# A two-layer hybrid encoder step: bias-table stores moved into down runs, the first block and the norms' statistics rearranged

**Profiler page.** One profiled execution on the slowest core, in us unless ns is written; L12 is line 12 of the kernel. 1 busy time (PEld: TensorE's weight loads), 2 busy tenths in 40 slices (PEclk: granted clock), 3 DMA queues, 4 the chain that ended last, 5 costly groups with the idle time before them and its releaser, 6 DMA issues.

```text
span 2221.7 us, 38949 instructions
## 1 busy us (share of the span) xinstructions
PE 2112.8 (95%) x16308; PEld 2031.5 (91%) x16308; DVE 1415.6 (64%) x1983; ACT 953.6 (43%) x1481; POOL 296.3 (13%) x262
## 2 busy tenths in 40 slices
PE   4995999999999899999989999999999999999996
PEld 4995899998878899999989999999977899999996
DVE  5763668635444876847797775874544488586674
ACT  5532435323344453525454452532334545263450
POOL 1002000410101400000230000032010041000005
PEclk8998899999999999999999999999999999999998
DMA  6546545222312364636535563622231045464532
GB/s 170 153 125 160 139 116 139 86 89 67 111 59 74 114 162 118 167 113 163 142 100 149 141 178 98 167 86 79 77 120 50 30 138 151 120 170 133 140 108 69
DMA packets 99454, 265.10 MB, mean 119 GB/s; under 512 B 16336, under 2 KB 16384, under 8 KB 99280
## 3 DMA queue, kind: packets, MB, share of 16 engines
q1 hardware_dynamic: 75152, 200.65, 27.3%
q0 software_dynamic: 24128, 61.97, 14.5%
HBM read 255.28 MB, written 11.44 MB: 120 GB/s over the span
## 4 chain that ended last, share of the span: by engine, by line
PE 85%; DVE 6%; DMA 3%; issue 3%; ACT 2%; POOL 1%; SPq 0%; DVEq 0%; ACTq 0%
PE pu L679 26%; PE pu L757 19%; PE px L757 19%; PE px L679 11%; PE px L927 2%; PE px L896 2%; DMA raw<-in_down 2%; DMA raw_y<-in_gate_up 1%; PE px L907 1%; DVE wl L1353 1%; DVE zl L1426 1%; PE px L878 1%; PE px L872 1%; PE px L804 1%; PE pu L706 0%
## 5 line engine op out<-in xcount | busy, mean ns | idle before, releaser
L1022 ACT ACTIVATE wh<-raw 128x1024 fp32r<-128x1024 f32 (+1 forms) x116 | 118.1, 1018 | 328.9 <-PE pu L679 221.6
L679 PE MATMUL pu<-zh,wh 128*128 128x272 f32 x1056 | 235.7, 305 | 2.5 <-DVE wl L1353 1.5
L574 POOL DMA_DIRECT2D raw_y<-in_gate_up x88 | 76.9, 879 | 1187.3 <-DMA raw_y<-in_gate_up 1169.9
L679 PE MATMUL pu<-zl,wh 128*128 128x272 f32 x1056 | 219.3, 289 | 0.0
L679 PE MATMUL pu<-zh,wl 128*128 128x272 f32 x1056 | 219.3, 289 | 0.0
L1353 DVE TENSOR_TENSOR wl<-raw,wh 128x1024 fp32r<-128x1024 f32 (+2 forms) x140 | 171.0, 1221 | 40.3 <-ACT wh L1022 30.8
L679 PEld LDWEIGHTS pu<-zh,wh 128*128 128x128 f32 x1056 | 165.4, 191 | 10.1 <-issue 3.7
L679 PEld LDWEIGHTS pu<-zl,wh 128*128 128x128 f32 x1056 | 167.2, 190 | 0.0
L679 PEld LDWEIGHTS pu<-zh,wl 128*128 128x128 f32 x1056 | 166.6, 190 | 0.0
L1370 DVE TENSOR_TENSOR wl<-raw,wh 128x1024 fp32r<-128x1024 f32 x88 | 110.1, 1252 | 61.3 <-ACT wh L1041 60.4
L1041 ACT ACTIVATE wh<-raw 128x1024 fp32r<-128x1024 f32 x88 | 93.2, 1060 | 113.4 <-PE pu L757 40.2
(11 more groups left out here) (276 smaller groups left out, 6634.4 us busy)
## 6 DMA issues: line engine op xcount, KB each, us to landing
raw<-in_gate_up SPq DMA_DIRECT2D x88, 512.0 KB, 4.5
raw_y<-in_gate_up SPq DMA_DIRECT2D x88, 512.0 KB, 3.9
raw_y<-in_gate_up POOLq DMA_DIRECT2D x88, 512.0 KB, 5.6
raw<-in_down SPq DMA_DIRECT2D x64, 512.0 KB, 3.7
raw<-in_w_in SPq DMA_DIRECT2D x50, 512.0 KB, 3.4
raw_q<-in_gate_up SPq DMA_DIRECT2D x88, 256.0 KB, 3.8
raw<-in_down SPq DMA_DIRECT2D x32, 384.0 KB, 3.3
raw<-in_w_out SPq DMA_DIRECT2D x16, 512.0 KB, 3.5
```

The lines of the kernel that those rows point to most:

```text
L574: pool.dma_start(raw_y[b % 2][:, :, :], gate_up[layer, i, mat, 1].rearrange("p (t c) -> p t c", t=2), accum_op=ALU.add).then_inc(y_summed[ ...
L679: mm = pe.matmul(out[:, a, 0:HALF], w[slot][:, k * P:(k + 1) * P], z[:, k, a * HALF:(a + 1) * HALF], start=(first and n == 0), stop=(last ...
L1022: act.activation(unit_hi[slot][0:rows, 0:columns], raw_of(("unit", U))[0:rows, 0:columns], ACT.Copy)\
```

**Old kernel.**

| | us |
|---|---|
| median of 3 runs (2223.72 to 2224.43) | 2223.93 |
| the profiled execution, its own time | 2223.62 |
| its span, first to last instruction | 2221.7 |
| TensorE (PE) busy | 2112.8 |
| VectorE (DVE) busy | 1415.6 |
| ScalarE (ACT) busy | 953.6 |
| GpSimd (POOL) busy | 296.3 |

**Computes.**

```python
x = x + 0.5 * swiglu(rmsnorm(x, norm_ffn1), wg1, wu1, wd1)     # 1024 -> 2816 -> 1024
x = x + merge(gla(z), chunk_band_attention(z)) @ w_out         # z = rmsnorm(x) @ w_in
x = x + 0.5 * swiglu(rmsnorm(x, norm_ffn2), wg2, wu2, wd2)
...
rmsnorm(x, g) = x * rsqrt(mean(x * x) + eps) * g
swiglu(h)     = (silu(h @ wg) * (h @ wu)) @ wd
```

**Patch.** It does this:
- SP's first loads: raw of block 0 two places earlier, y of block 0 four places earlier, ahead of x tiles 2, 6, 3 and 7.
- POOL: the extended table is stored behind the first two accumulates. The eight stores go out in pairs, behind the accumulates of blocks 7 and 15 of FFNs 0 and 1. Each layer waits only for its own four. POOL leaves out the last square of each later norm, and its addition (`SQ_STEPS`).
- ACT squares that last tile into sil (`last_square`), and PE's `stats` adds it with two more matmuls. The statistics of norms 0, 2, 3 and 5 go to the banks C and D of block 1 instead of B and C, so PE's wait for the root moves from the start of block 1 to s1. The root is taken in two halves.
- At the end of a group, the split of the third down weight moves behind a22's copy on ACT and behind `hidden_lo` on DVE.
- `stage` waits for its two tiles one by one. The first block's splits, sums and squares stand in another order on ACT and DVE. Before FFN 1 and 3, `v_sums` stands behind out unit 4 instead of 5, and the second `t_split` behind the last sum of x.

```diff
+SQ_STEPS = 2 * KT - 3
...
-            return px[0] if n == 1 or norm == 3 * DEPTH else sides(2 * layer + n // 2, 0)[1][0]
+            if n == 1 or norm == 3 * DEPTH:
+                return [px[0][:, a, 0:HALF] for a in range(2)]
+            return [half[:, 1, 0:HALF] for half in sides(2 * layer + n // 2, 0)[1]]
...
             for n, k in enumerate(PAIRED[1:]):
-                if n == 3:
+                if n == 1:
                     sp.dma_start(raw[0][:, :], gate_up1[0, 0, 0, 0]).then_inc(raw_loaded[0], 16)
                 sp.dma_start(x[:, k, :], x_rows[:, k, :]).then_inc(x_loaded[k], 16)
+                if n == 2:
+                    sp.dma_start(raw_y[0][:, :, :], gate_up1[0, 0, 0, :, :, 0:SUB].rearrange("t p c -> p t c"))\
+                        .then_inc(y_loaded[0], 16)
...
-            def squares(norm, order, before_last=None):
-
-                base = (norm - 1) * (2 * KT - 1)
-                for n, m in enumerate(order):
+            def squares(norm, order):
+
+                base = (norm - 1) * SQ_STEPS
+                for n, m in enumerate(order[:-1]):
                     pool.wait_ge(x_summed, x_sum(norm, n))
-                    if n == KT - 1 and before_last:
-                        pool.wait_ge(zt_lo, before_last)
...
+            def ffn_sums(f, gate_up):
+                for n in range(2, BLOCKS):
+                    sums(f * BLOCKS + n, gate_up)
+                    if f < 2 and n in (2 * GROUPS[1][0] + 1, 2 * GROUPS[2][0] + 1):
+                        skews(f * B_HEADS + (0 if n < 2 * GROUPS[2][0] else 4))
 
             for b in range(2):
                 sums(b, gate_up1)
-            ffn_sums(0, gate_up1, 2, BLOCKS // 2)
             pool.wait_ge(ext_made, 2)
             pool.dma_start(ext_dram, ext[:, :]).then_inc(ext_stored, 16)
             pool.wait_ge(ext_stored, 16)
-            for n in range(0, DEPTH * B_HEADS, 2):
-
-                l, h = n // B_HEADS, n % B_HEADS
-                src = bass.AP(ext_dram.tensor, n * EXT + P - 1, [[EXT, 2], [-1, P], [1, BAND]])
-                pool.dma_start(skew[l, h:h + 2], src).then_inc(skew_stored, 16)
+
+            def skews(n0):
+
+                for n in (n0, n0 + 2):
+                    l, h = n // B_HEADS, n % B_HEADS
+                    src = bass.AP(ext_dram.tensor, n * EXT + P - 1, [[EXT, 2], [-1, P], [1, BAND]])
+                    pool.dma_start(skew[l, h:h + 2], src).then_inc(skew_stored, 16)
...
                 squares(3 * layer + 1, STRAIGHT)
+                pool.wait_ge(x_summed, x_sum(3 * layer + 1, KT - 1))
...
-                pool.wait_ge(skew_stored, 8 * DEPTH * B_HEADS)
+                pool.wait_ge(skew_stored, 8 * B_HEADS * (layer + 1))
...
-                squares = [sq_acc[:, :]] if norm else first_squares
+                squares = [sq_acc[:, :], sil[:, :]] if norm else first_squares
                 for a in range(2):
                     for n, sq in enumerate(squares):
-                        if norm == 0 and a == 0:
-                            pe.wait_ge(sq_made, n + 1)
-                        mm = pe.matmul(sums_in(norm)[:, a, 0:HALF], ones[:, :], sq[:, a * HALF:(a + 1) * HALF],
+                        if a == 0 and sq is not squares[0] or norm == 0:
+                            pe.wait_ge(sq_made, KT + norm if norm else n + 1)
+                        mm = pe.matmul(sums_in(norm)[a], ones[:, :], sq[:, a * HALF:(a + 1) * HALF],
...
-                if i == 0 and mat == 1:
-                    pe.wait_ge(rms_ready, f // 2 * 3 + f % 2 * 2 + 1)
                 for p, kk in FIRST_ORDER if first else IN_ORDER:
...
                     if kk == 0:
+                        if i == 0 and mat == 1 and p == "s1":
+                            pe.wait_ge(rms_ready, 2 * (f // 2 * 3 + f % 2 * 2) + 2)
...
+            def last_square(m):
+                act.activation(sil[:, :], x[:, m, :], ACT.Square).then_inc(sq_made, 1)
...
                     run_split(b, 1)
-                    run_split(b, 2)
                 if b % BLOCKS == 0:
                     rms_of(b // BLOCKS // 2 * 3 + b // BLOCKS % 2 * 2)
                 copy_out(b, "a22", part[:, 1, 0, :])
                 if after is not None:
                     q_split(after)
                 else:
+                    run_split(b, 2)
                     block_end(b)
...
             stage(0, 2, gain)
+            t_split(0, 0)
+            stage(0, 3, gain)
             b_split(0, 2)
-            stage(0, 3, gain)
+            t_split(0, 1)
             b_split(0, 3)
+            square(0)
             y_split(0)
-            t_split(0, 0)
-            t_split(0, 1)
+            square(1)
+            t_split(0, 2)
+            square(2)
+            square(3)
             v_split(0)
-            t_split(0, 2)
             t_split(0, 3)
             q_split(0)
-            for k in range(KT):
-                act.activation(first_squares[k], x[:, k, :], ACT.Square).then_inc(sq_made, 1)
+            for k in range(4, KT):
+                square(k)
...
                 v_split(b)
+                last_square(PAIRED[-1])
                 act.wait_ge(unit_done, U + (OUT + KT + 2))
...
                 block_end(b)
                 if after is None:
                     hidden_lo(b)
+                    run_split(b, 2)
...
                     if n == 7:
                         t_split(f, 0)
-                        t_split(f, 1)
...
-                    elif n == 5:
+                    elif n == 4:
                         v_sums(b)
                     elif n == 6:
                         x_split(b)
+                    if n == 7:
+                        t_split(f, 1)
```

More of the change, by code:

```diff
@@ L487, in side_loads @@
                     sp.wait_ge(v_made, b - 1)
-                sp.dma_start(raw_y[b % 2][:, :, :], w[:, :, 0:SUB].rearrange("t p c -> p t c")).then_inc(y_loaded[b % 2], 16)
+                if b:
+                    sp.dma_start(raw_y[b % 2][:, :, :], w[:, :, 0:SUB].rearrange("t p c -> p t c"))\
+                        .then_inc(y_loaded[b % 2], 16)
                 if b >= 2:
@@ L575, in sums @@
                                accum_op=ALU.add).then_inc(y_summed[b % 2], 16)
-            def ffn_sums(f, gate_up, first, end):
-                for b in range(f * BLOCKS + first, f * BLOCKS + end):
-                    sums(b, gate_up)
+            def ffn_sums(f, gate_up):
[3 more added lines that the diff above has]
+                        skews(f * B_HEADS + (0 if n < 2 * GROUPS[2][0] else 4))
             for b in range(2):
                 sums(b, gate_up1)
-            ffn_sums(0, gate_up1, 2, BLOCKS // 2)
             pool.wait_ge(ext_made, 2)
@@ L648, in _ @@
                     sums(first_block(2 * layer + 1, 0) + n, gate_up2)
-                squares(3 * layer + 2, PAIRED, 4 * (2 * layer + 2))
-                ffn_sums(2 * layer + 1, gate_up2, 2, BLOCKS)
+                squares(3 * layer + 2, PAIRED)
+                ffn_sums(2 * layer + 1, gate_up2)
                 if layer < DEPTH - 1:
@@ L653, in _ @@
                         sums(first_block(2 * layer + 2, 0) + n, gate_up1)
-                    squares(3 * layer + 3, PAIRED, 4 * (2 * layer + 3))
+                    squares(3 * layer + 3, PAIRED)
                 else:
@@ L658, in _ @@
             for m in range(FINAL_DVE, KT):
-                pool.wait_ge(sq_step, 3 * DEPTH * (2 * KT - 1))
+                pool.wait_ge(sq_step, 3 * DEPTH * SQ_STEPS)
+                pool.wait_ge(sq_made, KT + 3 * DEPTH)
                 pool.tensor_scalar(x[:, m, :], x[:, m, :], g1[:, DEPTH * KT + m:DEPTH * KT + m + 1], None, ALU.mult)\
@@ L1030, in rms_of @@
                 act.wait_ge(stats_done, norm + 1)
-                act.activation(two(S[:, :]), sums_in(norm)[:, :, 0:HALF], ACT.Sqrt, bias=eps[:, :],
-                               scale=1.0 / D_MODEL).then_inc(rms_ready, 1)
+                for a, sums in enumerate(sums_in(norm)):
+                    act.activation(S[:, a * HALF:(a + 1) * HALF], sums, ACT.Sqrt, bias=eps[:, :],
+                                   scale=1.0 / D_MODEL).then_inc(rms_ready, 1)
+            def last_square(m):
+                act.activation(sil[:, :], x[:, m, :], ACT.Square).then_inc(sq_made, 1)
             def x_split(b):
@@ L1067, in stage @@
                     act.wait_ge(x_loaded[kk], 16)
-                    act.wait_ge(x_loaded[kk + 4], 16)
                 else:
-                    act.wait_ge(x_summed, x_sum(f // 2 * 3 + f % 2 * 2, 2 * kk + 1))
+                    act.wait_ge(x_summed, x_sum(f // 2 * 3 + f % 2 * 2, 2 * kk))
                 if f == 2 and kk:
@@ L1073, in stage @@
                 act.activation(zf[:, 0:8:7, :], two(x[:, kk, :]), ACT.Copy, scale=gain(kk)).then_inc(z_staged, 1)
+                if f:
+                    act.wait_ge(x_summed, x_sum(f // 2 * 3 + f % 2 * 2, 2 * kk + 1))
+                else:
+                    act.wait_ge(x_loaded[kk + 4], 16)
```

(23 more changed lines are left out.)

8 lines of the change are left out of this document (2 added, 6 removed).

**After the run.** Change in run time: -2.3%.

The changed kernel takes 2171.97 us (median of 4 runs, 2167.85 to 2174.36) against 2223.82 for the kernel before: a ratio of 0.9765, with a 95% interval of 0.9748 to 0.9782. The forecast was 2169 us, in a range of 2160 to 2181; by the medians the gain is 51.9 us, and the forecast was 54.9.

What follows compares the result with a forecast made beforehand. TensorE is busy 95% of the span, so gains come only where it waits or runs slowly. Terms sum to 55.9 us, less 1 for delayed loads: 54.9 off the 2223.93 us median gives 2169, range 2160 to 2181.

Steps and rivals of the forecast that it cites:

- stores, second group of FFN 0: Stores in pairs ahead of down runs: the second group's whole excess over FFN 2's goes, 34.57 us.
- other waits for hl: Third down weight split last: four waits at down run starts shrink by 6.7 us, slow matmuls by 1.6; 8.3 us.
- first block: Four squares ahead of q's split: a11's copy ends near 31.1 instead of 36.73; gain 5.7 us, between 2.2 and 7.2.
- root waits less statistics, FFN 1 to 3: Before block 1: 5.9 us of square root waits vanish, less 0.92 per FFN for added matmuls; gain 3.1 us.
- order before FFN 1 and 3: Loss of 2.5 us each from earlier v sums against gains up to the whole zxl wait, 4.0 each; taken as 0.
- before FFN 2: Two copies of 0.6 us leave DVE's path; gain 1.2 us, between 0 and the whole 3.8 us wait.
- end: After the last sum of x, a square on ACT and three matmuls of 0.46 finish sooner; gain 2.7 us.
- loads delayed by stores: Weight loads slowed while stores are in flight; a loss of 1 us taken off the sum.
- The first rival: Stores delay the down runs: third weight late, hl waits stay about 2 to 4 us; 2181 us, chance 0.12.
- slower than before: Stores slow every load in four down runs, to about 13 us on average; 2224 us and up, chance 0.03.
- The rival in which the block gains nothing: First block: DVE or later x tiles take the copy's place; 5.7 us less gain, 2175 us, chance 0.07.
- Tables: Square between Copy and Sqrt on ACT costed at nothing; rival: six table loads cost 4 to 8 us, chance 0.05.

Runs made afterwards that it cites:

- e3: Changed kernel with all eight stores at once behind the accumulate of block 7 of FFN 0; 2171.36 us, ratio 0.9763.
- e9: Changed kernel with the four pairs of stores mid-group, behind the accumulates of blocks 10 and 18 of FFN 0 and 1; 2183.33 us, ratio 0.9816.
- e5: Changed kernel with the third down weight's split back ahead of a22's copy (ACT) and the last sums (DVE); 2175.34 us, ratio 0.9783.
- e2: Kernel before the change with only the stores changed (order, place, each layer's own wait); 2188.83 us, ratio 0.9844.
- e11: e4 with, in norms 2 and 5 alone, the last square on POOL again and two statistics matmuls; 2163.69 us, ratio 0.9733.
- e6: Changed kernel with the first block's splits, sums and squares in the old order on ACT and DVE; 2175.56 us, ratio 0.9788.
- e8: Changed kernel with the last square of every later norm on POOL again and two statistics matmuls instead of four; 2175.27 us, ratio 0.9778.
- e12: Repeat of e4: changed kernel with v's sums before FFN 1 and 3 behind out unit 5; 2165.01 us, ratio 0.9733.
- e4: Changed kernel with v's sums before FFN 1 and 3 back behind out unit 5; 2164.92 us, ratio 0.9739.
- e10: e4 with the second t split also back ahead of the last sum of x; 2166.17 us, ratio 0.9740.
- e1: The changed kernel again, no edit; 2170.68 us, ratio 0.9766.
- e7: Changed kernel with the first block's loads in SP's old order, ACT and DVE order kept as changed; 2170.88 us, ratio 0.9761.

**Why the prediction was right, step by step.**

The forecast's terms against the traces:

| term | forecast | measured | from |
|---|---|---|---|
| stores, second group of FFN 0 | 34.57 | 34.57 | 167.42 - 132.85 |
| other waits for hl | 8.3 | 10.3 | 0.4 + 1.5 + 1.6 + 1.3 + 5.5, by groups; no wait for hl stood in the first |
| first block | 5.7 (2.2 to 7.2) | 8.5 | 52.22 - 43.72 |
| root waits less statistics, FFN 1 to 3 | 3.1 | 0.2 | -0.2 + 1.0 - 0.6, block 0 to block 1 |
| norms 1 and 4 | 0.3 | 0.7 | 2 x (6.68 - 6.35) |
| end | 2.7 | 2.4 | 69.2 - 66.8, from the last down run |
| order before FFN 1 and 3 | 0 | -1.3 | +0.3 - 1.6, mixer to block 0 |
| before FFN 2 | 1.2 | 0.4 | 144.88 - 144.50 |
| loads delayed by stores | -1 | 0 | down runs of 36.09 and 48.10 |

The measured column adds to 55.8 (55.7 without rounding), the forecast's to 54.9. The large term is exact in this trace. That the small ones agree in sum is partly luck: waits for hl and first block were 4.8 us too small together, norms and delayed loads 1.4; the roots, the two orders and the end were 5.3 too large. And this is the fastest of the four executions: by the medians, for which the forecast was made, the gain is 51.9 us, 3 less than forecast. Of the range, the lower end is not what its terms give: with the first block at 7.2 and half of FFN 1's and 3's zxl waits gone it would be about 2163.5.

**Stores.** The step held: the whole excess goes. But of the two reasons that I gave, the cover of the down run and the number outstanding that falls to two, e3 and e9 show that the first is what counts. Eight at once under the cover cost nothing; two without it cost 3 us. The first rival does not occur: no wait for hl is left in the trace after. Slow loads do occur, and they need no stores: in the kernel before, third weights took 8.63 and 8.91 us in FFN 1 and 3, where no store was on its way. e3's loads of 8.17 and 8.52 us agree with the 8.8 of the earlier trace rows, and a run with two buffers takes them. Likewise slower than before: on the chains of all the traces no down weight took more than 9.7 us, where that mechanism needs 13. One reading was too generous: the row of 60 matmuls holds 2.8 of the 4.6 us of slow matmuls that it was to show; the next down run of FFN 0, with 312 matmuls in 40.88 us, holds 1.5 more. The Trainium skill (DMA: Bandwidth & Descriptors, "Queues, rings and completion order") has each DMA engine take turns among its queues; e9's 8.15 us for a load by SP beside POOL's stores agrees with that.

**The third split.** For FFN 1 and 2 the mechanism held: with the split back (e5), waits of 0.7 to 1.1 us return there. For the largest piece, FFN 3's 5.5 us, it is not shown: that wait was gone in e2 with the stores alone, and it does not come back in e5. Why it went stays open; these waits depend on when the third weight lands. So of the 10.3 us e5 gives back 3.4 (0.9 + 1.4 + 1.1); its other 3.7 us stand in FFN 0, where the forecast had counted the wait of 2.4 with the stores. The term was also mis-sized: I left 0.4 us of FFN 3's wait and counted slow matmuls only there; all waits went, and each shorter one had 0.2 to 0.3 us of slow matmuls behind it. The new place does not cover everything: in e11's trace, behind a third weight that took 9.49 us, a wait for hl of 1.1 us stands in FFN 2.

**First block.** In this trace the step that was mis-sized is the copy's end. It came at 30.00 us, not 31.1. The timeline of ACT after:

```profile
29.62 0.38 ACT L1104 ACTIVATE tk<-px 128x272 f32<-128x272 f32 x1
```

So PE resumed 6.7 us earlier (36.82 to 30.09). The rest I had not counted: 0.4 for the root, and 1.35 since the 45 matmuls behind the wait took 5.91 us instead of 7.26. Neither this nor so early a copy is to be had in each execution: in the ten other traces with this order PE resumed at 29.09 to 31.73 us, so that 31.1 lies within what occurs, the 45 matmuls took 7.41 to 8.66 us, and block 1 began at 44.94 to 48.10. The median of the eleven starts is 45.92, 6.3 us ahead of the 52.22 before. So part of the 8.5 is the luck of this execution, and the forecast's 5.7 is near what the others show. The rival in which the block gains nothing falls by e6.

**Root waits.** The step "so they vanish: 5.9 - 3 x 0.92" failed in FFN 1 and 3. The waits for the root did vanish, and the four matmuls take 1.83 us as priced. In FFN 2 block 0 is 1.02 us shorter (9.17 to 8.15), which is 1.93 - 0.92 within the rounding. But in FFN 1 and 3 the 54 matmuls ahead of the statistics take 10.74 and 10.52 us, with the wait among them, instead of 9.50 and 8.85. I had taken that time as fixed. Two things lengthen it. The chain of FFN 1's block 0 before, then after:

```profile
761.61 9.50 PE px L757 x54
```

```profile
717.56 1.94 PE px L766 x9
719.50 0.84 issue
720.34 7.96 PE px L766 x45
```

The tenth matmul is the first of s2, which needs the copy of a11. ACT after:

```profile
717.32 0.64 ACT L1045 ACTIVATE sil<-x 128x544 f32<-128x544 f32 x1
...
719.87 0.37 ACT L1104 ACTIVATE tk<-px 128x272 f32<-128x272 f32 x1
```

The first thing is the place of the last square on ACT: the copy now stands behind it. In every trace with that square on ACT the tenth matmul starts 2.77 to 2.79 us after block 0 in FFN 1 and 3; with the square on POOL it is 2.23 or 2.24 (before, and in FFN 1 of e8 and e11). So the square costs 0.54 us in each of the two FFNs, for which the forecast had no term. The second is the pace behind it: the other 45 matmuls take 7.96 and 7.75 us instead of 7.27 and 6.61. Windows after, from the start of block 0 to block 1 of FFN 1, 2 and 3 (the third number from the end is the granted clock, which was 0.79 and 0.86 in FFN 1 and 3 before):

```profile
717.56:730.51 12.95, 12.11 (x67) 11.51 (x68) 9.06 (x9) 7.52 (x10) 0.00 (x0) 0.74 0.32 78
1097.11:1105.26 8.15, 8.15 (x58) 7.84 (x59) 5.55 (x6) 4.11 (x6) 0.00 (x0) 1.00 0.50 121
1779.61:1792.34 12.73, 12.32 (x67) 11.72 (x68) 9.06 (x9) 7.52 (x10) 0.19 (x1) 0.73 0.38 82
```

What lowers the pace is not settled. It is not DVE's wait for the raw load, since e12, without it, has 8.38 and 7.71 us for these 45; and the number of statistics matmuls does not decide it either, as in FFN 1 e8 has 7.30 and e11 8.54, both with two.

**Order before FFN 1 and 3.** I put the early sums' loss (2.5 each) equal to what the t split, the staging and POOL's missing operations give back, and took 0. e4 and e12 have the loss at 2 to 2.8 each, inside the range; e10 has the t split at only 0.5 on average. So the net of these two is a loss of about 2 in each (37.40 - 35.32 and 37.13 - 35.22), and the version without the early sums is the faster one. Before FFN 2, where I had 1.2 for two copies, DVE's wait for the last copy fell from 1.46 to 0.81 us, and the sum behind it took 0.98 instead of 0.73: 0.4 is left.

**Tables.** No term, and rightly: ACT's table loads are 20 in both kernels. One group of them after, which answers to the earlier trace rows:

```profile
L1041 ACT ACT_TABLE_LOAD x7 | 9.0, 1283 | 0.1
```

The squares now stand between Copy and Sqrt and pay no load of their own. The Trainium skill (ScalarE: Activation LUTs, "Table sets: the hidden batching unit") does not name square among the functions of every set; this trace has it in the sets used here.

**The end.** 2.35 us of 2.7 between the last sum of x and the reciprocal's end: the matmuls that I had at 3 x 0.46 took 1.66.

**What to carry to other kernels.**

Work that nobody waits for still has to be given a place in its queue where what stands behind it is not needed soon: the same eight stores cost 34 us in one go inside a group, 12 in pairs there, and nothing, in pairs or in one go, ahead of a down run. When a step is moved earlier, look at the load that it reads: one unit earlier, v's sums waited 3.4 us for a load that shares two buffers, on the engine that sets the pace there. When a step is moved to another engine, look at what stands behind it: the last square saved 2.4 us at the end of the kernel and cost 0.54 in FFN 1 and in FFN 3, where a copy that PE needs came behind it. And a wait that is removed ahead of TensorE may not come back in full, as the matmuls behind it can run slower.

The version to keep is e4, the changed kernel with v's sums behind unit 5: 2165 us in two series, 0.9733 and 0.9739 of the time before.

**What I had not expected of the hardware.**

The clock in the first block. Its last 45 matmuls, with a spread of 2.75 us between traces, begin at the pace of the lower level (1.2 GHz), 0.23 us from one to the next, and go over to 0.13 at a time that differs by some us from execution to execution. Windows of e1, then of e7:

```profile
31.00:33.00 2.00, 2.00 (x10) 2.00 (x10) 1.97 (x3) 0.00 (x0) 0.23 (x1) 0.50 0.84 177
33.00:35.00 2.00, 2.00 (x16) 2.00 (x16) 0.32 (x1) 0.40 (x1) 0.00 (x0) 0.91 0.99 186
```

```profile
31.00:33.00 2.00, 2.00 (x11) 2.00 (x10) 1.56 (x3) 0.00 (x0) 0.00 (x0) 1.00 1.00 152
33.00:35.00 2.00, 2.00 (x11) 2.00 (x10) 0.00 (x0) 0.40 (x1) 0.00 (x0) 1.00 1.00 236
```

In e1 the record says 0.50 for ten matmuls in 2 us; in e7 the pace is the same (eleven), and the record says 1.00. So a granted clock of 1.00 is no proof of full pace; the matmuls' spacing is. The mixer has the like: one stretch of it had a clock of 0.83 in e12, where e4's was 1.00, and cost 3.0 us between two traces of one kernel (262.42 and 259.42 us from the mixer's start to the out units). With the first load, after which PE's first wait is 12.0 to 15.3 us, these differences are as large as the spread between executions of the changed kernel (2167.85 to 2174.84). Only the first block is shown to make such a difference there: block 1 begins 1.2 us later in e1 than in the first trace, and the spans, 2167.2 and 2166.0, differ by as much.

```profile
527.00:547.00 20.00, 19.99 (x128) 18.09 (x127) 9.23 (x52) 7.41 (x17) 9.19 (x15) 0.83 0.59 218
```

POOL's standstill came again in e3: the eighth store waited 22.18 us in one place and 22.64 in another, with different loads beside it.
